# The long convolution's taps made in the first stage, kept off the chip, and loaded back

### What is the reference?

```python
def hyena_filters(n, P):
    ...
    hid = jnp.sin(freq * (z @ P['hy_pos_w1'].astype(f32) + P['hy_pos_b1'].astype(f32)))
    hid = jnp.sin(freq * (hid @ P['hy_pos_w2'].astype(f32) + P['hy_pos_b2'].astype(f32)))
    filt = (hid @ P['hy_pos_w3'].astype(f32)).reshape(n, HY_ORDER, 2, HY_WIDTH)
    filt = filt * jnp.exp(-t_norm[:, None, None, None] * jnp.abs(P['hy_decay'].astype(f32)))
    fwd, bwd = filt[:, :, 0], filt[:, :, 1]
    taps = jnp.concatenate([fwd, jnp.zeros_like(fwd[:1]), jnp.flip(bwd[1:], axis=0)], axis=0)
    taps = taps / (jnp.sum(jnp.abs(taps), axis=0, keepdims=True) + EPS)
    return jnp.fft.rfft(taps, axis=0)
...
    for o, gate in enumerate((x1, x2)):
        zf = jnp.fft.rfft(z, n=2 * n, axis=1)
        conv = jnp.fft.irfft(zf * filt[None, :, o], n=2 * n, axis=1)[:, :n]
        z = gate * (conv + skip[o] * z)
```

### Which lines change?

The sine layers, the filter products, the windows and the sums and differences move from the two Hyena stages into `mod_stage`. The four results (sum and difference for two orders, 1 MB each) are stored to memory off the chip and loaded at the start of `hyena_stage`. The decay, formerly broadcast by the load, is spread over the partitions by a product with ones. Half of the eight squares of x are folded on VectorE ahead of TensorE's sum. The magnitudes become the larger of |sum| and |difference|, which is |forward| + |backward|. In `hyena_stage` the taps of order 1 are transformed before the inverse of order 0.

```diff
+        @block.gpsimd
+        def _(pool):
+            early.loads(pool)
+            for o in range(2):
+                for n in (4 * o, 4 * o + 2):
+                    early.sums(pool, n)
+                early.store(pool, o)
...
+            early.decay(act, 0)
+            early.decay(act, 1)
+            early.sine(act, 0)
+            early.window(act, 0)
+            early.window(act, 1)
+            early.sine(act, 1)
+            copy_rows(0)
+            early.window(act, 2)
+            early.window(act, 3)
+            act.wait_ge(x_in, 16)
+            act.wait_ge(early.dec_done, 2)
+            for t in range(KD):
+                x_stats.square(act, t)
+            act.wait_ge(ctx_in, 16)
+            for t in range(KD):
+                c_stats.square(act, t)
+            for n in range(4, 8):
+                early.window(act, n)
+            copy_rows(1)
+            x_stats.root(act)
+            copy_rows(2)
+            c_stats.root(act)
+            copy_rows(3)
...
+            early.layer(pe, 0)
+            pe.wait_ge(ones_set, 1)
+            early.spread(pe)
+            pe.wait_ge(act_ready, 2)
+            pe.wait_ge(ident_in, 32)
+            mods(0, 0)
+            early.layer(pe, 1)
+            mods(0, 1)
+            for n in range(3):
+                early.filters(pe, n)
+            pe.wait_ge(folded, FOLDS)
+            for t in (0,) + tuple(range(FOLDS + 1, KD)):
+                pe.wait_ge(x_stats.squared, t + 1)
+                ins = pe.matmul(x_stats.sum, K.ones[:, :], x_stats.sq[:, t, :], start=(t == 0), stop=(t == KD - 1))
+            ins.then_inc(x_stats.summed, KD)
+            early.filters(pe, 3)
+            mods(1, 0)
+            mods(1, 1)
+            turn(0)
+            early.filters(pe, 4)
+            early.filters(pe, 5)
+            mods(2, 0)
+            mods(2, 1)
+            turn(1)
+            early.filters(pe, 6)
+            pe.wait_ge(x_stats.rooted, 1)
+            for t in range(KD):
+                c_stats.add(pe, t)
+            early.filters(pe, 7)
+            mods(3, 0)
+            mods(3, 1)
+            turn(2)
             turn(GROUPS - 1)
...
+            early.phase(dve, 0)
+            early.phase(dve, 1)
+            early.taps(dve, 0)
+            early.taps(dve, 1)
+            early.taps(dve, 2)
+            early.sums(dve, 1)
+            for t in range(1, FOLDS + 1):
+                fold(t)
+            early.taps(dve, 3)
+            early.sums(dve, 3)
+            early.taps(dve, 4)
+            early.taps(dve, 5)
+            early.sums(dve, 5)
+            early.taps(dve, 6)
+            early.taps(dve, 7)
+            early.sums(dve, 7)
             x_stats.invert(dve)
             c_stats.invert(dve)
             dve.wait_ge(turned, GROUPS)
...
+        if pair == 0:
+            act.wait_ge(K.taps_stored, 64)
...
-                if g >= 1:
-                    hidden.pe(pe, g - 1)
...
-                if t in (3, 7):
-                    hidden.dve(dve, t // 4)
...
+class EarlyTaps:
...
+    def loads(self, pool):
         T = self.K.T
-        for dst, src in ((self.pos, T["k_pos"]), (self.w1, T["hy_pos_w1"]), (self.w2, T["hy_pos_w2"]),
-                         (self.cols, T["hy_cols"])):
-            pool.dma_start(dst, src).then_inc(self.K.loaded, 16)
-
-    def pe(self, pe, layer):
+        pool.dma_start(self.pos, T["k_pos"]).then_inc(self.small_in, 16)
+        pool.dma_start(self.w1, T["hy_pos_w1"]).then_inc(self.small_in, 16)
+        for h in range(2):
+            pool.dma_start(self.cols[64 * h:64 * h + 64], T["hy_cols"]).then_inc(self.small_in, 16)
+        pool.dma_start(self.row, T["hy_decay"]).then_inc(self.row_in, 16)
+        for h in range(2):
+            for d in range(2):
+                pool.dma_start(self.w2[64 * h:64 * h + 64, 64 * d:64 * d + 64], T["hy_pos_w2"]).then_inc(self.small_in, 16)
+        pool.dma_start(self.table, T["k_hy_table"][:, 256:261]).then_inc(self.row_in, 16)
+        w3 = T["hy_pos_w3"].rearrange("f (o d c) -> d f o c", o=2, d=2)
+        for d in range(2):
+            pool.dma_start(self.w3[64 * d:64 * d + 64], w3[d]).then_inc(self.w3_in, 16)
...
+    def spread(self, pe):
+
+        pe.wait_ge(self.row_in, 32)
+        for j in range(4):
+            ins = pe.matmul(self.K.ps[:, 4 + j, :], self.K.ones[0:1, :], self.row[:, j * S:(j + 1) * S], start=True,
+                            stop=True)
+            if j % 2:
+                ins.then_inc(self.spread_done, 1)
+
+    def filters(self, pe, n):
+        if n == 0:
+            pe.wait_ge(self.w3_in, 32)
+            pe.wait_ge(self.sin_done, 2)
+        if n < 2:
+            pe.wait_ge(self.dec_done, n + 1)
+        else:
+            pe.wait_ge(self.g_done, self.g_count(n - 2))
+        for d in range(2):
+            rows = slice(64 * d, 64 * d + 64)
+            ins = pe.matmul(self.banks(n)[:, d, :], phase_tokens(self.hid, n % 4)[rows], self.w3[rows, n // 4, :], start=True,
+                            stop=True)
+        ins.then_inc(self.filt_done, 1)
...
+    def taps(self, dve, n):
+
+        g, w, ps = self.g[n % 3], self.win[n % 4], self.banks(n)
+        dve.wait_ge(self.filt_done, n + 1)
+        dve.wait_ge(self.win_done, n + 1)
+        if n >= 3:
+            self.wait_sums(dve, n - 3)
+        if n % 4 == 0:
+            dve.wait_ge(self.row_in, 32)
+            dve.tensor_tensor(g[:, 0, :], ps[:, 0, :], w[:, 0, :], ALU.mult).then_inc(self.g_done, 1)
+            dve.scalar_tensor_tensor(g[:, 1, :], ps[:, 1, :], self.table[:, 4:5], w[:, 1, :], ALU.mult, ALU.mult)\
+                .then_inc(self.g_done, 1)
+        else:
+            dve.tensor_tensor(g, ps, w, ALU.mult).then_inc(self.g_done, 1)
+
+    def wait_sums(self, eng, n):
+        eng.wait_ge(self.odd_done if n % 2 else self.even_done, 2 * (n // 2 + 1))
+
+    def sums(self, eng, n):
+        g, done = self.g[n % 3], self.odd_done if n % 2 else self.even_done
+        eng.wait_ge(self.g_done, self.g_count(n))
+        for dest, op in ((self.total, ALU.add), (self.diff, ALU.subtract)):
+            eng.tensor_tensor(dest[n // 4][:, n % 4, :], g[:, 0, :], g[:, 1, :], op).then_inc(done, 1)
+
+    def store(self, pool, o):
+        self.wait_sums(pool, 4 * o + 2)
+        self.wait_sums(pool, 4 * o + 3)
+        for i, v in enumerate((self.total[o], self.diff[o])):
+            pool.dma_start(self.K.taps[2 * o + i], flat(v)).then_inc(self.K.taps_stored, 16)
...
             K.start(sp)
-            for dst, src in ((w3[1], T["hy_pos_w3"][:, 1024:2048]),
-                             (dec[1].rearrange("p d c -> p (d c)"), T["hy_decay"][:, 1024:2048].broadcast_to([P, 1024]))):
-                sp.dma_start(dst, src).then_inc(filters_in, 16)
+            sp.wait_ge(K.taps_stored, 64)
+            for o in range(2):
+                for i, v in enumerate((total[o], diff[o])):
+                    sp.dma_start(flat(v), K.taps[2 * o + i]).then_inc(taps_in[o], 16)
...
                 if j == 0:
-                    q = q_of("f", o, 1)
+                    q = q_of("f", 1, 1) if o else q_of("f", 1, 0)
                     pe.wait_ge(fixed, 2 * o + 2)
-                    pe.wait_ge(rows, 2 * o + 2)
-                    pe.wait_ge(scaled, 1 if o == 0 else 2)
+                    pe.wait_ge(f_rows, 2)
+                    pe.wait_ge(scaled, 2)
...
-            filters(0, 0)
             arrived(K, pe, n0, 1)
-            groups("z", 0, 0, "DB")
-            filters(0, 1)
-            groups("z", 0, 0, "AC")
-            filters(0, 2)
-            groups("z", 0, 1, "DB")
-            filters(0, 3)
-            groups("z", 0, 1, "AC")
+            groups("z", 0, 0, "DBAC")
+            groups("z", 0, 1, "DBAC")
             groups("f", 0, 0, "DB")
             sums(0)
             patched_taps(0)
             edge(0)
             columns(0)
             groups("f", 0, 1, "DBAC")
-            filters(1, 0)
+            sums(1)
+            groups("f", 1, 0, "DB")
+            patched_taps(1)
+            edge(1)
+            columns(1)
             arrived(K, pe, n0 + 1, 1)
             inverse(0, 0)
             inverse(0, 1)
-            filters(1, 1)
-            groups("z", 1, 0, "DB")
-            filters(1, 2)
-            groups("z", 1, 0, "AC")
-            filters(1, 3)
+            groups("z", 1, 0, "DBAC")
             groups("z", 1, 1, "DBAC")
-            groups("f", 1, 0, "DB")
-            sums(1)
-            patched_taps(1)
-            edge(1)
-            columns(1)
             groups("f", 1, 1, "DBAC")
             inverse(1, 0)
...
+            magnitude(0)
             evict("z", 0, 0)
             row("z", 0)
-            magnitude(0, 0)
-            window(0, 2)
-            magnitude(0, 1)
-            window(0, 3)
             evict("z", 0, 1)
-            magnitude(0, 2)
-            magnitude(0, 3)
-            decay(1)
-            window(1, 0)
+            magnitude(1)
             evict("f", 0, 0)
             row("f", 0)
```

(42 more changed lines are left out.)

### Where does the old version spend its time?

The page is one execution under the profiler, slowest core; times in us unless marked ns, Lnnn a source line. Parts: engine busy times, 40 slices in busy tenths (PEclk is TensorE's granted clock), DMA queues, the critical chain, the costliest instruction groups (busy, mean ns, idle before and its releaser), DMA issues. The chain is left out here.

```text
span 2201.6 us, 23390 instructions
## 1 busy us (share of the span) xinstructions
PE 2062.1 (94%) x9326; PEld 1577.0 (72%) x9326; DVE 1141.6 (52%) x1431; ACT 855.8 (39%) x1067; POOL 606.5 (28%) x216
## 2 busy tenths in 40 slices
PE   6898999998989999799999979999899999999997
PEld 3667755673368888577888756787688887888886
DVE  3445558457764674589888557206502244222223
ACT  3442324233222223468777438415422242222221
POOL 0322201120024444012211023430144444434431
PEclk9999999999999999899999989999999999999999
DMA  7222210120035554379999822231122244222311
GB/s 253 96 77 92 82 33 1 57 78 14 0 119 177 172 192 171 115 264 370 361 378 367 314 78 86 89 102 35 31 85 91 91 134 134 92 80 76 114 39 39
DMA packets 170426, 285.20 MB, mean 130 GB/s; under 512 B 12159, under 2 KB 69702, under 8 KB 170324
## 3 DMA queue, kind: packets, MB, share of 16 engines
q1 hardware_dynamic: 164580, 272.06, 36.4%
q0 software_dynamic: 5744, 11.72, 1.5%
HBM read 275.10 MB, written 16.83 MB: 133 GB/s over the span
## 5 line engine op out<-in xcount | busy, mean ns | idle before, releaser
L130 POOL TENSOR_TENSOR region<-weights,region 128x2048 fp32r<-128x2048 f32 (+2 forms) x92 | 358.2, 3897 | 825.1 <-ACT region L124 543.9
L258 PE MATMUL ps<-region 128*128 128x512 f32 (+1 forms) x1336 | 528.2, 395 | 34.8 <-DVE region L596 11.5
L261 PE MATMUL ps<-region 128*128 128x512 f32 (+1 forms) x1336 | 518.2, 388 | 0.0
L262 PE MATMUL ps<-region 128*128 128x512 f32 (+1 forms) x1336 | 517.8, 388 | 0.0
L258 PEld LDWEIGHTS ps<-region 128*128 128x128 f32 x1336 | 257.8, 193 | 97.7 <-POOL region L130 13.6
L261 PEld LDWEIGHTS ps<-region 128*128 128x128 f32 x1336 | 258.1, 193 | 51.5 <-issue 3.7
L262 PEld LDWEIGHTS ps<-region 128*128 128x128 f32 x1336 | 257.9, 193 | 49.8
L124 ACT ACTIVATE region<-weights 128x2048 fp32r<-128x2048 f32 (+3 forms) x93 | 149.1, 1607 | 246.7 <-PE ps L262 241.7
L3180 DVE TENSOR_TENSOR region<-weights,region 128x2048 fp32r<-128x2048 f32 x92 | 209.9, 2287 | 31.8 <-ACT region L3091 31.3
L3091 ACT ACTIVATE region<-weights 128x2048 fp32r<-128x2048 f32 x92 | 176.4, 1919 | 62.0 <-DMA weights<-moe_w_up 22.7
L301 PE MATMUL ps<-region 128*128 128x512 f32 x480 | 190.0, 396 | 4.0 <-DVE region L4317 2.9
(11 more groups left out here) (467 smaller groups left out, 2734.4 us busy)
## 6 DMA issues: line engine op xcount, KB each, us to landing
weights<-w_in SPq DMA_DIRECT2D x54, 1024.0 KB, 5.3
weights<-moe_w_gate SPq DMA_DIRECT2D x32, 1024.0 KB, 7.5
weights<-moe_w_up SPq DMA_DIRECT2D x32, 1024.0 KB, 7.8
weights<-moe_w_down SPq DMA_DIRECT2D x32, 1024.0 KB, 7.6
region<-w_mod_rows SPq DMA_DIRECT2D x32, 512.0 KB, 4.6
weights<-w_mlp_in SPq DMA_DIRECT2D x16, 1024.0 KB, 5.2
weights<-w_mlp_out SPq DMA_DIRECT2D x16, 1024.0 KB, 5.0
weights<-w_mod SPq DMA_DIRECT2D x8, 1024.0 KB, 10.0
```

Source lines behind the costliest of these rows:

```text
L130: eng.tensor_tensor(flat(self.part(K, n, 1)), flat(self.ring.view(n)), flat(self.part(K, n, 0)).bitcast(F32), ALU.subtract).then_inc(self. ...
L258: ins = pe.matmul(out, l_hi, r_hi, start=(start and k == 0), stop=False)
L261: pe.matmul(out, l_hi, r_lo, start=False, stop=False)
L262: ins = pe.matmul(out, l_lo, r_hi, start=False, stop=(stop and k == kt - 1))
```

### How long did it take before?

| what | value |
|---|---|
| time, median of 3 | 2199.41 us |
| span of the profiled execution | 2201.6 us |
| PE busy | 2062.1 us, 94% |
| DVE busy | 1141.6 us, 52% |
| ACT busy | 855.8 us, 39% |
| POOL busy | 606.5 us, 28% |
| first product with x in the stage after the first | at 43.91 us |
| convolution stage, first to last TensorE instruction | 493.71 to 630.52 us |
| in it (493.7 to 630.6): PE busy, DVE busy | 119.29 us, 102.46 us |

### What was expected?

The prediction took TensorE to bound the kernel almost everywhere, including the first stage once x arrives, with VectorE's products setting the convolution stage's pace. Its sum was 26 - 6 - 2 = 18 us slower: 2217 us, range 2203 to 2229.

### What happened to the run time?

New time over old: 1.0171, so slower.

The changed kernel takes 2240.74 us (median of 4 runs, 2232.44 to 2244.31) against 2200.64 us: ratio 1.0171, 95% interval 1.0147 to 1.0194. The medians lie 40.1 us apart, and the ratio stands for about 38 us; 18 us had been forecast. A second series of the same kernel gave 2233.73 us and 1.0144 (1.0110 to 1.0179). The profiled executions are 2230.6 us after and 2201.6 us before, 29.0 us apart.

The account below looks back on a forecast made before the run.

Parts of the forecast that it names:

- 6 won in the convolution stage: Convolution stage: filter steps go, first order loses 14 us, second wins 16 to 17, first taps' patch 3 earlier; net 6 less.
- 2 in the projection: Projection: the two hidden-layer products go, two passes of 0.61 us each, 2 us won.
- 2 for the layers: First stage, TensorE: the two small layers moved in add an estimated 2 us.
- I expect this stage to end 26 us later: First stage, bound by TensorE once x arrives: moved work and exposed reciprocals, less folding, end it 26 us later.
- The folds: First stage, TensorE: folding takes off four of the eight norm sums, 4.5 us saved.
- The eight filter steps: First stage, TensorE: eight filter steps moved in, 1.99 us each where they stood before, about 16 us added.
- The spread of the decay: First stage, TensorE: spreading the decay adds an estimated 5 us or so.
- The first filter: First stage: small loads, two sine layers and table loads must end before it, at 25 to 28 us; idle start absorbs little.
- exposed reciprocals: First stage, VectorE: reciprocals, formerly hidden behind TensorE's work, now come after the last sums, 5 us exposed.
- the first taps' patch: Convolution stage: the patch of the first taps comes an estimated 3 us earlier.
- the first order: Convolution stage: its inverse waits for the second's scale, both halves run behind the products; 14 us lost to last gated output.
- the second won: Convolution stage: second order, free of taps, needs about 46 us instead of 63 from the first's last gated output; 16 to 17 won.

### Why the direction was right and the size wrong

**The main cause.** The making of the taps was moved from a stage with idle time on TensorE into one that had none after x arrived (TensorE was busy for 22.05 of the 22.62 us from its first norm sum to VectorE's last instruction), and the first stage became 36.7 us longer: the second stage's first product moved from 43.91 to 80.65 us. With the making and storing left out, and the change to the convolution stage and the projection kept (other data of the same size being loaded), that product came at 43.69 us and the kernel took 2198.09 us, 0.2% (0.03 to 0.4%) less than before instead of 1.7% more. Two thirds of the delay, 24.2 us, arise ahead of the first norm sum: the first filter starts at 27.63 us, 11.2 us after the point where the sums had started (16.43), three filter steps take 5.4, and a wait for VectorE takes 7.7.

**Direction and forecast sum.** Forecast were 26 us lost in the first stage, 6 won in the convolution stage and 2 in the projection: 2217 us, 2203 to 2229. It came to 2240.74 and, in a second series, to 2233.73 us. Slower was right; the range was missed. The 26 us are also more than their own terms: 16 for the filter steps, 5 for the spread, 2 for the layers and 5 for the reciprocals, less 4.5 for the folds, are 23.5; where the other 2.5 lie it does not say.

**The step that failed: "I expect this stage to end 26 us later".** The sum counted work and put at nothing two waits that the new order makes; together they are 14 us at the next stage's first product, more than the 10.7 us by which 36.7 passes 26.

- The stores. GpSimd issued the last two of four stores at 64.73 us, and VectorE's last instruction ended at 69.45, but the next stage began only at 76.3. With these two stores issued in the next stage the gap fell from 6.90 to 0.85 us and the next stage's first product came 7.15 us earlier. The forecast took the stores for free. (Moved, they may not be free either: in that run the way from there to the projection's last turn took 447.6 us and not 443.3.)
- The folds. They add four of the eight squares of x on VectorE ahead of TensorE's sum, and were booked as 4.5 us saved on TensorE. They stand on VectorE behind three tiles of taps and one pair of sums, and TensorE waited 7.67 us for them; then the four sums that were left took 6.48 us at a mean granted clock of 0.57, mostly the lower of TensorE's two levels (1.2 GHz). With no folds, eight sums with no wait before them took 7.13 us at 1.00 (2.4 GHz), and the next stage's first product came 6.84 us earlier.

With both waits taken away, and the decay loaded to all partitions instead of spread by products, the first product came at 66.10, 22.2 us late: close to the forecast 26, but made otherwise than it said.

**Terms that had another size.** The eight filter steps, "about 16 us", took 10.8 us. Before, both directions' products read the same 64 rows, one after the other, 1.99 us a step; after, the second direction's operands lie in the other 64 rows, and a step at full pace takes 1.07 to 1.14 us. The Trainium skill says in "TensorEngine Tiling (Array Packing)", under Key Properties, that different tiles of the array can execute weight loads and products in parallel; this trace agrees, with 1.14 against 1.99 us. The spread of the decay, put at 5 us, took 7.16; but with the decay loaded in its place the next stage's first product came only 0.35 us earlier, as the load and ScalarE's work behind it then held the first filter (26.74 us, not 27.63).

**What held.** The first filter was put at 25 to 28 us and started at 27.63. The exposed reciprocals were put at 5 us; they took 4.96, though only 2.3 us of them show at the end of VectorE's work, whose delay is 30.4 us where that of TensorE's last turns is 28.1. In the convolution stage the first taps' patch came 3.1 us earlier counted from the end of the projection's last turn (TensorE's first product behind it from 35.5 to 32.4 us), as forecast; the first order lost 9.4 us up to its last gate (forecast: 14, less these 3) and the second won 13.1 (forecast: 16 to 17). The net was 3.7 us instead of 6, as the second order took 50.2 us and not 46. Of that 2.7 us are the clock: after 8.52 us of idle TensorE its last four transform products ran at a granted clock of 0.56, again mostly the lower level, and took 6.41 us, where eight passes at full pace take 3.70. Together with the projection 8 us had been forecast; in the run with nothing made or stored, what was taken away was worth 5 us (0.7 to 9).

**How the 36.7 us of the first stage add up in the profile.** First norm sum 24.2 later (16.43 to 40.66); sums themselves 2.6 shorter (9.08 to 6.48); a filter step before the second group of modulation products 1.1; from those products to the last ones 5.4 (10.1 become 15.5: four filter steps and 1.05 of waiting for a chunk of w_mod); to the end of VectorE's work 2.3; the border of the stages 6.3 (a gap of 0.55 becomes 6.90). Together 36.7.

**What stays open.** The two series lie 38 and 32 us from the kernel before by their ratios, the first pair of profiles 29.0. The parts of the program behind the convolution stage, which the change does not touch, took 1571.1 to 1576.6 us in different executions, and the granted clock in the 20 us from 60 us into the second stage was 0.74 in some (the profiled one before and both with moved stores) and 0.91 in the others. This is as large as what is missing; a cost of the change beyond the first stage was not found, nor is it ruled out below some 5 us.

One rival was not tried: the order within the first stage. x had landed by about 19 us (15.9 us after its load was issued; 12.5 before the change), but ScalarE squared it only from 31.42 us on, behind two sines and four windows, where it had started at 15.66; and TensorE's list has three filter steps ahead of the sums. How much of the 24.2 us would go if the squares and sums of x came first is not shown.

### What carries over to other kernels?

Work moved to an earlier stage is free only if that stage has idle time on the engine that bounds it, at the moment when its inputs are there; price the chain ahead of the first useful instruction and each wait between engines, not only the moved work, and look at what the engines' lists now put ahead of the stage's own chain. Work taken out of a stage is worth what its slowest engine gets back: some 18 us of TensorE's products (eight filter steps of 1.99 us, two hidden layers of 1.2) left two stages here and 5 us came home. A store that nothing in the stage needs can still hold the stage's border if its engine must finish there (6.90 us here). Issued in the next stage it no longer held the border, but of the 7.15 us won there 4.3 were lost again in the stages behind it: look at the whole time before calling it a gain.

### What did the hardware show that was not expected?

A stage's end waited for stores that only GpSimd had issued: 6.90 us, 0.85 with the two last stores moved to the next stage. The four stores landed 7.9 to 11.4 us after their issue.

Two fp32 products with 64 rows each, placed in different halves of the rows, ran together: 1.14 us a pair, against 1.99 us where both read the same 64 rows, the granted clock being 1.00 in both.

VectorE's sums and differences on memory took 2.36 us a pair while GpSimd did the same operation on other tiles (from 34.35 us), and 1.29 us while it did not:

```profile
34.19 2.36 DVE L1989 TENSOR_TENSOR region<-region 128x512 f32<-128x512 f32 x2
34.35 3.33 POOL L1989 TENSOR_TENSOR region<-region 128x512 f32<-128x512 f32 x2 [0.67 <-DVE region L1980]
...
49.52 1.29 DVE L1989 TENSOR_TENSOR region<-region 128x512 f32<-128x512 f32 x2
```

The Trainium skill, "SBUF — State Buffer", section "SBUF: two separate sides", says that a VectorE operation with two inputs in SBUF and a GpSimd operation that reads SBUF lock one shared port pair, the later one blocking; the 1.1 us more agree with that. The folds that TensorE waited for began in the same stretch: their four took 4.13 us, the longest 1.75 and the median 0.69.

Loaded to all partitions, the decay (512 KB for each order) took 10.5 us to land where GpSimd's queue loaded it among the first stage's other loads, and 4.4 us in the kernel before, where the weights' queue loaded it in later stages.
